# Page loads of the decode attention: each of two queues loads one kind of page, instead of half of both kinds

## The diff under test

Before, SyncE and GpSimd each load four of the eight K pages and four of the eight V pages of every unit, and each reads the page numbers of the next unit ahead, before it waits for the buffer. After, SyncE loads all eight K pages and GpSimd all eight V pages, and the eight page numbers are read after the wait for the buffer. Four semaphore pairs become two; the two places where later stages had counted on from a page semaphore get semaphores of their own, and one later stage counts from another page semaphore. The semaphore `dql_done` is made and not used.

```diff
@@ -229,10 +229,10 @@
         proj_stored = [sem(f"proj_stored{i}") for i in range(2)]
         xsum_done, xm_stored, pt_loaded, duq_loaded, duv_loaded = (sem(n) for n in (
             "x_sums", "x_means_stored", "page_table_loaded", "wuq_f32_loaded", "wuv_f32_loaded"))
-        ks_loaded, kp_loaded, vs_loaded, vp_loaded = ([sem(f"{n}{i}") for i in range(2)] for n in (
-            "k_pages_by_sp", "k_pages_by_pool", "v_pages_by_sp", "v_pages_by_pool"))
-        dc_done, dsq_done, dvar_done, drs_done, dn_done, dqn_done, qb_zero, qb_done = (sem("decode_" + n) for n in (
-            "columns", "squares", "var", "rsqrt", "normed", "q_nope", "q_blocks_zero", "q_blocks_done"))
+        kp_loaded = [sem(f"k_pages_loaded{i}") for i in range(2)]
+        vp_loaded = [sem(f"v_pages_loaded{i}") for i in range(2)]
+        dc_done, dsq_done, dvar_done, drs_done, dn_done, dqn_done, dql_done, qb_zero, qb_done = (sem("decode_" + n) for n in (
+            "columns", "squares", "var", "rsqrt", "normed", "q_nope", "q_rotated", "q_blocks_zero", "q_blocks_done"))
         bias_done, pet_done, sp_done, dm_done, we_done, wx_done, selw_done, olat_done, om_done = (sem("decode_" + n) for n in (
             "bias", "p_transposed", "new_products", "max_differences", "merge_weights", "weights_spread", "row_weights", "o_latent", "merged"))
 
...
@@ -260,27 +260,24 @@
 
             eng.wait_ge(proj_stored[m % 2], 16 * (m // 2 + 1))
 
-        SP_PAGES, POOL_PAGES = range(PG // 2), range(PG // 2, PG)
-
-        def page_numbers(eng, u, js):
+        def load_pages(eng, u, dst, lo, done):
 
             b, hf, _ = unit(u)
             at_0 = b * PAGES + hf * PG
-            return [eng.value_load(pt[0:1, at_0 + j:at_0 + j + 1], min_val=0, max_val=N_PHYS - 1) for j in js]
-
-        def load_k(eng, u, js, numbers, loaded):
+            regs = [eng.value_load(pt[0:1, at_0 + j:at_0 + j + 1], min_val=0, max_val=N_PHYS - 1) for j in range(PG)]
+            for j, page in enumerate(regs):
+                src = a["pages"][bass.ds(page, 1)].rearrange("o p c -> (o p) c")[:, lo:lo + dst.shape[-1]]
+                eng.dma_start(dst[:, u % 2, j, :], src).then_inc(done[u % 2], 16)
+
+        def load_k(sp, u):
             if u >= 2:
-                ds.wait(eng, ("u", u - 2))
-            for j, page in zip(js, numbers):
-                src = a["pages"][bass.ds(page, 1)].rearrange("o p c -> (o p) c")[:, 0:KW]
-                eng.dma_start(kpages[:, u % 2, j, :], src).then_inc(loaded[u % 2], 16)
-
-        def load_v(eng, u, js, numbers, loaded):
+                ds.wait(sp, ("u", u - 2))
+            load_pages(sp, u, kpages, 0, kp_loaded)
+
+        def load_v(pool, u):
             if u >= 2:
-                dq.wait(eng, ("val", u - 2))
-            for j, page in zip(js, numbers):
-                src = a["pages"][bass.ds(page, 1)].rearrange("o p c -> (o p) c")[:, KW:PW]
-                eng.dma_start(vpages[:, u % 2, j, :], src).then_inc(loaded[u % 2], 16)
+                dq.wait(pool, ("val", u - 2))
+            load_pages(pool, u, vpages, KW, vp_loaded)
 
         def sp_project(sp):
             def load_w(m):
...
@@ -295,17 +292,9 @@
                 x = a["x_T"].rearrange("(k p) t -> p k t", p=P)
                 sp.dma_start(x_part(xraw, i), x[:, 4 * h:4 * h + 4, b * BLK:(b + 1) * BLK]).then_inc(x_loaded[i], 16)
 
-            numbers = {}
-
             def after(p):
-                if p in VALUE_AT and VALUE_AT[p] + 2 < NU:
-                    u = VALUE_AT[p] + 2
-                    load_v(sp, u, SP_PAGES, numbers[u], vs_loaded)
-                    if u + 1 < NU:
-                        numbers[u + 1] = page_numbers(sp, u + 1, SP_PAGES)
                 if p in SCORE_AT and SCORE_AT[p] + 2 < NU:
-                    u = SCORE_AT[p] + 2
-                    load_k(sp, u, SP_PAGES, numbers[u], ks_loaded)
+                    load_k(sp, SCORE_AT[p] + 2)
                 if p == 10:
                     ds.read(sp, ("xm", 2))
                     sp.dma_start(scratch[ROW_KR, P - 1:P, :], xmrow[:]).then_inc(xm_stored, 16)
...
@@ -334,11 +323,7 @@
                 if m in (1, 2):
                     if m == 1:
                         sp.wait_ge(pt_loaded, 16)
-                    numbers[m - 1] = page_numbers(sp, m - 1, SP_PAGES)
-                    load_k(sp, m - 1, SP_PAGES, numbers[m - 1], ks_loaded)
-                    load_v(sp, m - 1, SP_PAGES, numbers[m - 1], vs_loaded)
-                    if m == 2:
-                        numbers[2] = page_numbers(sp, 2, SP_PAGES)
+                    load_k(sp, m - 1)
                 if m >= ROW_GG:
                     sp_gla_in(sp, m)
                     continue
...
@@ -444,12 +429,8 @@
             pool.wait_ge(xsum_done, 1)
             pool.memset(qb[:], 0.0).then_inc(qb_zero, 1)
             pool.wait_ge(pt_loaded, 16)
-            numbers = page_numbers(pool, 0, POOL_PAGES)
             for u in range(NU):
-                load_k(pool, u, POOL_PAGES, numbers, kp_loaded)
-                load_v(pool, u, POOL_PAGES, numbers, vp_loaded)
-                if u + 1 < NU:
-                    numbers = page_numbers(pool, u + 1, POOL_PAGES)
+                load_v(pool, u)
 
         def rope_rows(h):
 
...
@@ -506,8 +487,7 @@
                 key = ("val", u)
                 dq.begin(pe, key)
                 pe.wait_ge(pet_done, u + 1)
-                pe.wait_ge(vs_loaded[u % 2], 16 * len(SP_PAGES) * (u // 2 + 1))
-                pe.wait_ge(vp_loaded[u % 2], 16 * len(POOL_PAGES) * (u // 2 + 1))
+                pe.wait_ge(vp_loaded[u % 2], 16 * PG * (u // 2 + 1))
                 for j in range(PG):
                     g = j % 4
                     mm = pe.matmul(dq.of(key)[32 * g:32 * g + 32, 0:KVR], pet[:, u % 2, j, :], vpages[:, u % 2, j, :],
...
@@ -520,8 +500,7 @@
                 if u == 0:
                     pe.wait_ge(qb_done, 1)
                 ds.begin(pe, key)
-                pe.wait_ge(ks_loaded[u % 2], 16 * len(SP_PAGES) * (u // 2 + 1))
-                pe.wait_ge(kp_loaded[u % 2], 16 * len(POOL_PAGES) * (u // 2 + 1))
+                pe.wait_ge(kp_loaded[u % 2], 16 * PG * (u // 2 + 1))
                 o = ds.of(key)
                 for k in range(3):
                     for kq in range(4):
```

More of the change, by code:

```diff
@@ L1309, in hymba_step @@
             "ckv_squares", "cq_squares", "cq_squares_summed", "rms_var", "rms_root", "rstd_k", "rstd_q"))
-        mh_done, ml_done, cks_done, dnew_stored = (sem("mla_" + n) for n in ("hi", "lo", "ckv_scaled", "new_latent_stored"))
-        rows_stored, ROWS_BASE = vs_loaded[0], 16 * len(SP_PAGES) * NU // 2
+        mh_done, ml_done, cks_done, rows_stored, dnew_stored = (sem("mla_" + n) for n in ("hi", "lo", "ckv_scaled", "latent_stored", "new_latent_stored"))
         qs_stacked, QS_BASE = dnew_stored, 32
@@ L1510, in act_mla_in @@
             hi_of(act, "q1")
-            act.wait_ge(rows_stored, ROWS_BASE + 32)
+            act.wait_ge(rows_stored, 32)
             for t in range(8):
@@ L1885, in hymba_step @@
         WO_BASE = [16 * (NT // 2)] * 2 + [16] * 2
-        y_stored, YS_BASE = vs_loaded[1], 16 * len(SP_PAGES) * NU // 2
+        y_stored = sem("y_stored")
         wo_hi, wo_lo, mx_hi, mx_lo, wo_mm, z_done = (sem(n) for n in (
@@ L1892, in hymba_step @@
         zs_stored, zb_loaded, w1early_loaded, ONE_IN = x_loaded[3], x_loaded[4], x_loaded[5], 16
-        st_loaded, PAGES_IN = ks_loaded, 16 * len(SP_PAGES) * NU // 2
+        st_loaded, PAGES_IN = kp_loaded, 16 * PG * NU // 2
         hvb_stored, HVB_IN, hva_done, HVA_IN = (duv_loaded, gst_loaded), (16 * 1, 16 * 4), gr_ones, 1
@@ L3177, in sp_last @@
                     sp.dma_start(yT[:, 2 * j:2 * j + 2, C4[b]], y_block(b, slice(2 * j, 2 * j + 2))).then_inc(y_stored, 16)
-            sp.wait_ge(y_stored, YS_BASE + 64 * NBK)
+            sp.wait_ge(y_stored, 64 * NBK)
             sp.wait_ge(gst_stored, 80)
-            sp.wait_ge(rows_stored, ROWS_BASE + 32)
+            sp.wait_ge(rows_stored, 32)
         SP = [sp_project, sp_mla_in, sp_mla, sp_out, sp_hidden, sp_steps, sp_last]
```

## The program it belongs to

```python
DEC_BATCH, PAST_LEN, PAGE_SIZE, KV_RANK, MLA_ROPE, MLA_HEADS = 8, 2048, 128, 256, 64, 4
c_past = cache_ckv[l][page_table].reshape(DB, -1, KV_RANK)
kr_past = cache_krope[l][page_table].reshape(DB, -1, MLA_ROPE)
...
s_past = jnp.einsum('bthr,bsr->bhts', q_lat, c_past) + jnp.einsum('bthe,bse->bhts', q_rope, kr_past)
...
p = jax.nn.softmax(s, axis=-1).astype(c_new.dtype)
return (jnp.einsum('bhts,bsr->bthr', p[..., :P], c_past)
        + jnp.einsum('bhtu,bur->bthr', p[..., P:], c_new))
```

## The kernel as it stood

| | before |
|---|---|
| median of 3 runs | 1287.08 us (1287.02 to 1288.8) |
| profiled execution: its own time, its span | 1287.02 us, 1285.0 us |
| PE busy | 1232.2 us (96%) |
| DVE, ACT, POOL busy | 820.8, 561.3, 171.2 us |
| granted TensorE clock, mean | 0.99 |
| queue of the loads and stores by SyncE (q1) | 206.47 MB, 47.1% of 16 engines |
| queue of the loads by GpSimd (q0) | 18.88 MB, 4.6% |
| 100 to 150 us: PE busy, DMA share, GB/s | 49.58 us, 0.95, 313 |
| 150 to 200 us: PE busy, DMA share, GB/s | 50.00 us, 0.88, 290 |

### One profiled run, no edit

How to read it: one execution, slowest core, us unless ns; L and a number is a source line. 1 busy time by engine, 2 the same in 40 slices (tenths; PEclk the granted TensorE clock), 3 DMA queues, 4 the chain that set the end, 5 groups by cost and what they waited for, 6 DMA issues and landing times. The chain is left out here.

```text
span 1285.0 us, 24138 instructions
## 1 busy us (share of the span) xinstructions
PE 1232.2 (96%) x9666; PEld 1171.0 (91%) x9666; DVE 820.8 (64%) x1292; ACT 561.3 (44%) x927; POOL 171.2 (13%) x217
## 2 busy tenths in 40 slices
PE   7999999999898999999999999999999999999996
PEld 7988888899767887999999999999999999999996
DVE  4122222254797777676987787777658666568978
ACT  4313323143655447545654544444474233332435
POOL 3634442110000000133000000000000000000652
PEclk9999999999899999999999999999999999999998
DMA  8659898333411011522246977868597644554103
GB/s 310 214 181 318 296 308 254 109 108 93 125 45 42 1 50 67 186 79 64 78 157 246 304 271 244 297 246 299 191 320 275 217 168 172 197 198 143 56 19 114
DMA packets 116534, 226.89 MB, mean 177 GB/s; under 512 B 13204, under 2 KB 60582, under 8 KB 114119
## 3 DMA queue, kind: packets, MB, share of 16 engines
q1 hardware_dynamic: 110278, 206.47, 47.1%
q0 software_dynamic: 6144, 18.88, 4.6%
HBM read 165.54 MB, written 58.73 MB: 175 GB/s over the span
## 5 line engine op out<-in xcount | busy, mean ns | idle before, releaser
L2856 PE MATMUL psum<-step_hid_hi,step_w_hi 128*128 128x258 f32 x784 | 158.3, 283 | 1.2 <-DVE y_sums L2895 1.2
L2856 PE MATMUL psum<-step_hid_hi,step_w_lo 128*128 128x258 f32 x784 | 157.9, 283 | 0.0
L2856 PE MATMUL psum<-step_hid_lo,step_w_hi 128*128 128x258 f32 x784 | 157.3, 282 | 0.0
L370 PE MATMUL psum<-xTh,win_hi 128*128 128x344 f32 (+1 forms) x432 | 148.1, 343 | 9.5 <-DVE xTl L423 9.5
L370 PE MATMUL psum<-xTh,win_lo 128*128 128x344 f32 (+1 forms) x432 | 139.8, 324 | 0.0
L370 PE MATMUL psum<-xTl,win_hi 128*128 128x344 f32 (+1 forms) x432 | 139.7, 323 | 0.0
L2856 PEld LDWEIGHTS psum<-step_hid_hi,step_w_hi 128*128 128x128 f32 x784 | 122.1, 190 | 1.3 <-DVE step_w_lo L2831 1.3
L2856 PEld LDWEIGHTS psum<-step_hid_hi,step_w_lo 128*128 128x128 f32 x784 | 121.4, 190 | 0.0
L2856 PEld LDWEIGHTS psum<-step_hid_lo,step_w_hi 128*128 128x128 f32 x784 | 121.0, 189 | 0.0
L2473 PE MATMUL psum<-x_t_hi,w_variant_hi 128*128 128x258 f32 x512 | 103.9, 284 | 5.3 <-DVE hid_variants L2590 2.9
L2818 ACT ACTIVATE step_hid_hi<-step_hid_raw 128x2064 fp32r<-128x2064 f32 x21 | 40.6, 1935 | 149.3 <-PE psum L2856 132.3
(11 more groups left out here) (425 smaller groups left out, 2981.8 us busy)
## 6 DMA issues: line engine op xcount, KB each, us to landing
step_hid_raw<-hid_rows SPq DMA_DIRECT2D x21, 1032.0 KB, 7.4
w_raw<-in_w SPq DMA_DIRECT2D x16, 1024.0 KB, 5.1
hid_rows<-hid_variants SPq DMA_DIRECT2D x28, 516.0 KB, 3.6
step_w_raw<-w_sums SPq DMA_DIRECT2D x12, 1024.0 KB, 5.1
hid_rows<-hid_variants SPq DMA_DIRECT2D x14, 774.0 KB, 5.1
k_pages<-in_pages SPq DMA_DIRECT2D x64, 160.0 KB, 3.8
k_pages<-in_pages POOLq DMA_DIRECT2D x64, 160.0 KB, 4.2
step_w_raw<-in_w SPq DMA_DIRECT2D x9, 1024.0 KB, 5.1
```

What stands on the lines that cost most here:

```text
L370: mm = pe.matmul(psum[0:M, 3 * (m % 2) + b, 0:BLK], w[:, m % 2, k, 0:M], x[:, k, b * BLK:(b + 1) * BLK], start=(k == 0 and i == 0), stop=( ...
L2856: mm = pe.matmul(slot(d)[:, s, :], wt[r][:, w], ht[r][:, TH * f + s * BW:TH * f + (s + 1) * BW], start=(f == 0 and i == 0), stop=(f == G - ...
```

## On the chip

The edit cost 0.97% of the run time.

| | before | after |
|---|---|---|
| median | 1287.94 us (1287.02 to 1289.26, 4 runs) | 1299.05 us (1298.45 to 1300.57, 4 runs) |
| ratio, 95% interval | | 1.0097 (1.0075 to 1.0119) |
| profiled execution: its span | 1285.0 us | 1297.6 us |
| first to last score step of the decode attention | 144.75 us | 157.93 us |

The kernel became slower by 1.0%: 11.1 us between the medians, 12.6 us between the spans of the profiled executions. Three more executions of the kernel after are on record, at 1299.01, 1303.66 and 1303.99 us. The last line of the table is read from the maximum that VectorE takes after each score step (77.99 to 222.74 us before, 76.36 to 234.29 us after). This stretch grew by 13.2 us. The profiled execution after had come to it 1.6 us earlier and lost 1.0 us behind it, so the loss lies in this stretch.

A forecast was written before the change was run, and what follows sets the result against it. TensorE was taken to bound the stretch to about 225 us. Nothing removed from the path, nothing added at the median and about 1 us from a few late landings gave 1288.2 us, range 1285.5 to 1296.

The forecast's parts named there:

- what bounds the stretch: From the first tile projections to about 225 us, TensorE sets the time; among its waits no page load appears.
- that the change can only starve it: Splitting page loads differently can't shorten TensorE's stretch to about 225 us; about 1 us added from a few late landings.
- the price of the reads: Page-number reads after the buffer release: four took 2.27 us on GpSimd and 2.6 us on SyncE; each now reads eight.
- the sum: Release to landed pages: 13.4 us on GpSimd, 12.9 us on SyncE; some 16.5 us available, about 3 us left.
- close pair of units: Units three column blocks apart, 17.7 us between two releases; seven such pairs, SyncE 3 to 5 us behind after each.
- The landing: Time for issued pages to arrive: median 4.3 us for V pages on GpSimd, 3.9 us for K pages on SyncE.
- that SyncE keeps pace: SyncE needs 9.0 us a unit against one every 10.3 us, so it fits with stores and weight loads, but barely.
- the strongest other way: Burst landings stretch from 4 to 7 us, TensorE waits 1 to 2 us at seven places, 1296 us; slower had 0.42.
- Its V chain: On GpSimd, eight reads and eight V issues take 9.1 us; with 4.3 us landing, pages arrive 13.4 us after release.

## Review

### Why the prediction was wrong

The prediction was no change, 1288.2 us, within 1285.5 to 1296 us; measured were 1299.05 us.

**The main cause.** The change gives each of the two queues eight page-number reads and eight issues behind every release of a page buffer, where four issues stood before. For the K pages, which SyncE now loads alone, the path from release to data became too long for the time that TensorE leaves. There are two parts to it. SyncE's work for one unit (eight pages) grew to 10.64 us, longer than the 9.65 us in which TensorE takes a unit, so it was still behind when a buffer came free. And the reads now lie on the path. In the worst place 4.2 us behind, 5.4 us of reads, 4.9 us of issues and 5.8 us until the last page was in made 20.3 us, where TensorE came back after 16.1. TensorE waited for K pages 8.6 us in four places, and behind the two longest of these waits (2.2 and 4.2 us) its granted clock was partly 1.2 GHz, some 4.0 us of work. The runs show it from both sides: with the reads moved ahead of the wait and all else as after the kernel took 1288.43 us (ratio to the kernel before 1.0005, 0.9995 to 1.0015), and with half the reads left out (each number used for two pages, so that half of the pages are wrong ones) 1288.74 us (0.9999, 0.9989 to 1.0008). Each of these edits shortens both parts, so they don't divide the loss between them.

**Right: what bounds the stretch, and that the change can only starve it.** TensorE bound it, had no wait for pages before, and got such waits.

**Right, near enough: the price of the reads.** Eight reads were put at 4.5 us on GpSimd and 5.2 us on SyncE. In the kernel after, counted up to the first issue, they took 5.3 us on average on SyncE, 5.4 at the longest stall, and 5.2 on average on GpSimd, 0.7 more than forecast. The Trainium skill, "DMA: Bandwidth & Descriptors", section "Latency and other measured facts", puts the floor of a `tensor_load` at about 600 ns. The trace lies under it: a quick group of eight on SyncE (96.24 to 100.84 us) makes 4.6 / 8 = 0.58 us for a read with the register work behind it, of which the load's own row is 0.27 us.

**Wrong: the sum, and this is the step that failed.** The prediction worked out the path from release to pages as if the queue were free at the release: 13.4 us on GpSimd and 12.9 us on SyncE, against room for 16.5 us, "about 3 us are left". It also said that SyncE falls 3 to 5 us behind after each close pair of units, and never added the two. The trace shows 4.2 us at the longest stall. But the lag alone would have made 17.1 us, 1 us over the room of 16.1. The other missing part is the size of two terms. The landing was put at 3.9 us, the median of a single K page; a unit is ready with its last page, and that landed 5.3 us after the last issue at the median, in the kernel before (2.2 to 7.0 us) as in the kernel after. And eight issues took 4.9 us instead of 3.8. So 12.9 us became 20.3: 4.2 us behind, 0.2 of reads, 1.1 of issues, 1.9 of landing. GpSimd's path was mis-sized in the same way: at unit 9, where it was not behind, the V pages were in 16.6 us after the release, not 13.4. The room was smaller too: in the kernel before, four of the seven close pairs left SyncE only 15.0 to 15.7 us.

**Wrong: that SyncE keeps pace.** It was put at 9.0 us a unit against 10.3. Measured were 10.64 against 9.65. The 10.3 came from one pair of releases 17.7 us apart, three blocks of the projection, scaled to the 1.75 blocks of a unit; the mean over all 16 units was not taken. The 9.0 held nothing for stores, weight loads and gaps, which took 1.0 us a unit, and 3.8 us for issues that took 4.4; the reads, put at 5.2, took 5.3. Of these some 0.6 us a unit are single slow reads, each of which began within 3.5 us of the issue of a store of a projection tile.

**Wrong in its reason: the strongest other way.** It had 1 to 2 us of waiting at each of seven close pairs, from landings stretched by bursts, 1296 us. The waits came in four places, three of them close pairs, and the bursts cost nothing: the last K page landed no later behind its issue than before (5.3 us at the median in both), and with eight K pages still issued as one burst, but the numbers read ahead, no time was lost. That SyncE would already be behind was the part of it that came true.

**Missed: GpSimd.** Its V chain was judged to fit by the same sum. With the reads ahead on SyncE alone the kernel took 1293.35 us (ratio 1.0030, 1.0017 to 1.0043), with 3.4 us of waits for V pages; with both ahead 1288.43 us. So with K in time GpSimd's late reads cost 4 to 5 us, and the kernel after hid them behind the waits for K pages, where no row told of them. What SyncE's late reads cost by themselves was not measured.

**What neither part does alone.** Each queue's pages of one kind, with reads ahead: 1288.43 us. Reads behind the wait, four on each engine with kinds shared: 1287.93 us. Eight reads on each engine behind the waits with kinds shared: 1293.97 us (1.0040, 1.0026 to 1.0054); there SyncE was 7.9 us behind at the one wait of TensorE, with a shorter path from release to pages. It is the load on an engine between two releases that counts, together with where it lies.

### What to carry to other kernels

An issuing queue has a budget: the time between two releases, averaged over all units and not read from one pair. Add up everything that it issues and reads in that time, and add what it is then behind to the path from release to landing, with the landing of the last transfer and not the median of one. Where the sum passes the room, reading addresses ahead of the wait can win it back; here it cost nothing and won all. When a queue stops waiting for the engine that it feeds, look at how far it falls behind: with the reads ahead SyncE had no wait for 130 us either, but at most 6.5 us stood between a release and its first issue, and nothing was lost. And once the first late queue is mended the second one may show.

### What the runs showed of the hardware

- A page-number read on SyncE is 0.58 us with its register work (table load alone 0.27 us at the median). Single loads took up to 1.6 us there and up to 1.7 on GpSimd. From 76 us on, all 77 loads over 0.5 us in the eight traces began within 3.5 us of the issue of a store of a projection tile, out of 204 that did; of the 1220 other loads none was as slow. A run with the stores issued behind the K loads did not change this, because the reads then followed the stores as closely as before. How the store slows the load is not shown.
- Behind waits of 2.2 and 4.2 us in an otherwise gapless stretch of TensorE the granted clock was 0.79 over the next 8.3 us and 0.55 over the next 5.2 us, which added 4.0 us to 8.6 us of waiting.
- Eight issues of 160 KB on SyncE took 3.94 to 4.9 us in the kernel after, 0.49 to 0.61 us each, where four before took 1.88 us at best, 0.47 each, and up to 3.0 us.
- The last page of a unit landed 5.3 us behind its issue on SyncE at the median, with eight K pages in a row as with four, where the median of all single K pages was 3.9 us before and 3.1 us after.
